# Reordering VectorE's work around the mixing of a hybrid retention and gating block

**Profiler page.** The page is one execution under the profiler, slowest core; times in us unless marked ns, Lnnn a source line. Parts: engine busy times, 40 slices in busy tenths (PEclk is TensorE's granted clock), DMA queues, the critical chain, the costliest instruction groups (busy, mean ns, idle before and its releaser), DMA issues.

```text
span 3119.2 us, 47734 instructions; the slowest of 8 cores (3094.9 to 3119.2 us)
## 1 busy us (share of the span) xinstructions
PE 2951.4 (95%) x14736; PEld 1418.5 (45%) x15024; DVE 1924.9 (62%) x3990; ACT 1153.0 (37%) x1742; POOL 429.1 (14%) x451
## 2 busy tenths in 40 slices
PE   7899998999999999999999999999999999999995
PEld 3444444444444444444444444444444445444442
DVE  4557565575665666656675665766657665566744
ACT  2424244342443424434244342434434244342322
POOL 1112121020200102011020110202011020110201
PEclk9999999999999999999999999999999999999997
DMA  9998889776563635546354463634536354364531
GB/s 187 190 173 216 182 200 240 191 205 190 184 221 135 231 136 176 177 149 230 133 188 169 142 224 136 227 132 163 202 145 231 136 180 174 140 227 142 185 123 67
DMA packets 82759, 552.15 MB, mean 177 GB/s; under 512 B 9426, under 2 KB 9426, under 8 KB 22100
## 3 DMA queue, kind: packets, MB, share of 16 engines
q1 hardware_dynamic: 65524, 439.46, 40.2%
q0 software_dynamic: 16992, 109.62, 17.3%
HBM read 566.38 MB, written 58.72 MB: 200 GB/s over the span
## 4 chain that ended last, share of the span: by engine, by line
PE 69%; DVE 14%; issue 7%; DMA 6%; POOL 1%; ACT 1%; DVEq 0%; SPq 0%; ACTq 0%; POOLq 0%
PE bank L362 28%; PE bank L352 13%; PE bank L459 7%; PE bank L387 7%; PE bank L446 6%; DMA wsc<-ring 2%; DVE sv L773 2%; DMA ring<-wall 2%; PE bank L468 2%; DVE Xr L712 1%; DVE Fp L730 1%; DMA ring<-wsc 1%; DVE Fp L731 1%; POOL st_sv L1016 1%; DVE qxT L746 1%
## 5 line engine op out<-in xcount | busy, mean ns | idle before, releaser
L352 PE MATMUL bank<-ring,hT 128*128 128x512 bf16 x3504 | 786.3, 381 | 22.2 <-DMA ring<-wsc 9.0
L362 PE MATMUL bank<-hT,ring 128*128 128x512 bf16 x3488 | 776.3, 379 | 7.6 <-DMA ring<-wall 1.7
L352 PEld LDWEIGHTS bank<-ring,hT 128*128 128x128 bf16 x3584 | 350.1, 98 | 439.5 <-issue 29.6
L362 PEld LDWEIGHTS bank<-hT,ring 128*128 128x128 bf16 x3584 | 347.8, 98 | 411.1 <-issue 2.4
L557 ACT ACTIVATE SQ<-Xr 128x512 bf16<-128x512 f32 x256 | 161.2, 630 | 602.2 <-DVE Xr L892 520.0
L1011 POOL TENSOR_TENSOR Xr<-Xr,F 128x512 f32<-128x512 f32 x128 | 165.4, 1296 | 869.3 <-DVE F L719 869.2
L459 PE MATMUL bank<-hT,ring 128*128 128x512 bf16 x992 | 243.1, 381 | 6.9 <-DVE hT L706 4.8
L362 PE MATMUL bank<-gu,ring 128*128 128x512 bf16 x992 | 236.0, 380 | 7.8 <-DMA ring<-wall 3.8
L362 PE MATMUL bank<-retT,ring 128*128 128x512 bf16 x1008 | 233.9, 380 | 0.8
L387 PE MATMUL bank<-hT,ring 128*128 128x512 bf16 x1008 | 227.7, 382 | 6.7 <-DVE hT L698 5.9
L446 PE MATMUL bank<-mergedT,ring 128*128 128x512 bf16 x1008 | 225.3, 379 | 5.7 <-DVE mergedT L885 4.9
(11 more groups left out here) (88 smaller groups left out, 3424.9 us busy)
## 6 DMA issues: line engine op xcount, KB each, us to landing
ring<-wsc SPq DMA_DIRECT2D x316, 1024.0 KB, 5.9
ring<-wall POOLq DMA_DIRECT2D x68, 1024.0 KB, 13.4
Fp<-xt SPq DMA_DIRECT2D x64, 512.0 KB, 5.7
Xr<-xt SPq DMA_DIRECT2D x32, 1024.0 KB, 14.2
out<-Xr POOLq DMA_DIRECT2D x32, 1024.0 KB, 9.3
wsc<-ring SPq DMA_DIRECT2D x24, 1024.0 KB, 10.6
cs<-cstab SPq DMA_DIRECT2D x16, 896.0 KB, 6.2
pT<-pt POOLq DMA_DIRECT2D x16, 256.0 KB, 7.7
```

The costliest lines, as they stand in the source:

```text
L352: ins = h.matmul(o, lhsT=hv[:, kt, chunk(c)], rhs=w[:, kt, :], start=(kt == 0), stop=(kt == 7))
L362: ins = h.matmul(o, lhsT=w[:, kt, chunk(m)], rhs=src[:, kt, :], start=(kt == 0), stop=(kt == 7))
```

**Starting point.**

| what | value |
|---|---|
| median of 3 runs | 3118.28 us (3116.28 to 3122.9) |
| the profiled execution's own time | 3120.77 us |
| its span, slowest core (all cores) | 3119.2 us (3094.9 to 3119.2) |
| TensorE matmuls busy | 2951.4 us, 95% |
| VectorE busy | 1924.9 us, 62% |
| ScalarE busy | 1153.0 us, 37% |
| GpSimd busy | 429.1 us, 14% |
| granted TensorE clock, both dies | 0.983 |

**Computes.**

```python
h = rms_norm(x, g_mixer)                       # x: (16, 4096, 1024) float32
q, k, v, ret_gate, su, sv, sgu_gate, merge_ret, merge_sgu = split(h @ w_in)
# A: retention in chunks of 128, 4 heads, q and k rotated
scores = (q k^T) * decay;  inner = scores v
state  = k^T (v * zeta) + gamma^128 * state;  cross = (q * xi) state_before
ret = unit_norm(inner + cross) * silu(ret_gate)
# B: spatial gating in chunks of 128, 4 groups
sgu = gelu(su) * (W_s unit_norm(gelu(sv)) + b) * silu(sgu_gate)
merged = sigmoid(merge_ret) * (ret @ w_ret_out) + sigmoid(merge_sgu) * (sgu @ w_sgu_out)
x = x + merged @ w_out
x = x + sigmoid(rms_norm(x, g_ple) @ w_ple_gate) * (p @ w_ple_proj)
return rms_norm(x, g_final)
```

**Patch.** VectorE's result products (root and out_piece of the stage before) and q_xi move from in front of v's norm to behind the mixing products, where the result products alternate with the square sums of the next stage. v's norm is split: each chunk's statistics are aggregated, and the norm follows one chunk behind. In the retention, the statistics of a chunk come in front of the state update. GpSimd's stores of the result and SyncE's reload of Xr move behind the projections that follow. The mixing's constants are made in stage 0 behind k's rotation. The last stage's result is stored in eight pieces on two queues and not in two halves on one.

```diff
--- before.py
+++ after.py
@@ -248,6 +248,7 @@
         x_in = sems("x_in", 4)
         xr_in = sems("xr_in", 2)
         xr_out = sems("xr_out", 2)
+        last_even, last_odd = sems("last_even", 4), sems("last_odd", 4)
         p_in = sems("p_in", 2)
         cs_in = sem("cs_in")
         ring_in = sems("ring_in", NRING)
@@ -631,6 +632,8 @@
                         if hf == 0:
                             h.wait_ge(k_roped, 4 * s + c + 1)
                         evict(("sv", s, c, hf), Fp[:, c, half(hf)], AF.Gelu)
+                if s == 0:
+                    h.wait_ge(const_dve, 6)
                 for dt in range(8):
                     if dt >= 2:
                         h.wait_ge(gated, 8 * s + dt - 1)
@@ -772,12 +775,15 @@
                 h.wait_ge(*evac("sv", s, c, hf))
                 h.bn_stats(out=sv12[:, c, hf * 6:(hf + 1) * 6], in_=Fp[:, c, half(hf)]).then_inc(sv_stats, 1)
 
-            def sv_norm(s, c):
+            def sv_aggr_(s, c):
                 i = 4 * s + c
                 h.wait_ge(sv_stats, 8 * s + c + 5)
                 h.bn_aggr(out=st_sv[:, c, 0:2], in_=sv12[:, c, :].rearrange("p (a b) -> p a b", a=2, b=6)).then_inc(sv_aggr, 1)
                 h.wait_ge(sv_aggr, i + 1)
                 h.tensor_scalar(out=st_sv[:, c, 2:3], in0=st_sv[:, c, 1:2], scalar1=GN_EPS, scalar2=None, op0=ALU.add).then_inc(sv_eps, 1)
+
+            def sv_norm(s, c):
+                i = 4 * s + c
                 h.wait_ge(sv_rstd, i + 1)
                 if s > 0 and c == 0:
                     h.wait_ge(*full("rk", s - 1, 3, 1))
@@ -807,6 +813,18 @@
                 kr = [U[("rr", s, c, 0)][0], U[("rr", s, c, 1)][0]]
                 kk = [U[("rk", s, c, 0)][0], U[("rk", s, c, 1)][0]]
                 par = c % 2
+                src = [bank[kr[hd // 2]][:, (hd % 2) * 256:(hd % 2 + 1) * 256] for hd in range(4)]
+                h.wait_ge(*full("rr", s, c, 1))
+                for hd in range(4):
+                    ins = h.bn_stats(out=rt24[:, par, hd * 6:(hd + 1) * 6], in_=src[hd])
+                ins.then_inc(rt_stats, 1)
+                h.wait_ge(rt_stats, i + 1)
+                for hd in range(4):
+                    ins = h.bn_aggr(out=st_mv[:, c, 2 * hd:2 * hd + 2], in_=rt24[:, par, hd * 6:(hd + 1) * 6].unsqueeze(1))
+                ins.then_inc(rt_aggr, 1)
+                mv2 = st_mv[:, c].rearrange("p (h t) -> p h t", h=4, t=2)
+                h.wait_ge(rt_aggr, i + 1)
+                h.tensor_scalar(out=st_rs[:, c, 0:4], in0=mv2[:, :, 1], scalar1=GN_EPS, scalar2=None, op0=ALU.add).then_inc(ret_eps, 1)
                 if s % 8 == 0 and c == 0:
                     h.wait_ge(state_zero, 2 * (s // 8) + 2)
                 for hd in range(4):
@@ -820,17 +838,6 @@
                 h.wait_ge(*evac("rk", s, c, 0))
                 h.wait_ge(*evac("rk", s, c, 1))
                 h.tensor_copy(out=state_bf[:], in_=state32[:]).then_inc(state_done, 1)
-                src = [bank[kr[hd // 2]][:, (hd % 2) * 256:(hd % 2 + 1) * 256] for hd in range(4)]
-                for hd in range(4):
-                    ins = h.bn_stats(out=rt24[:, par, hd * 6:(hd + 1) * 6], in_=src[hd])
-                ins.then_inc(rt_stats, 1)
-                h.wait_ge(rt_stats, i + 1)
-                for hd in range(4):
-                    ins = h.bn_aggr(out=st_mv[:, c, 2 * hd:2 * hd + 2], in_=rt24[:, par, hd * 6:(hd + 1) * 6].unsqueeze(1))
-                ins.then_inc(rt_aggr, 1)
-                mv2 = st_mv[:, c].rearrange("p (h t) -> p h t", h=4, t=2)
-                h.wait_ge(rt_aggr, i + 1)
-                h.tensor_scalar(out=st_rs[:, c, 0:4], in0=mv2[:, :, 1], scalar1=GN_EPS, scalar2=None, op0=ALU.add).then_inc(ret_eps, 1)
                 h.wait_ge(*evac("rg", s, c, 0))
                 h.wait_ge(*evac("rg", s, c, 1))
                 if c == 0:
@@ -891,26 +898,28 @@
                 h.wait_ge(*full("d", s, m))
                 h.tensor_tensor(out=Xr[:, m, :], in0=bank[k][:], in1=Xr[:, m, :], op=ALU.add).then_inc(bank_evac[k], 1)
 
+            def mixing_constants():
+                h.wait_ge(ws_in, 16)
+                h.tensor_tensor(out=v3(wsT[:], 4, 128), in0=v3(wsp[:, W_WST:W_END], 4, 128),
+                                in1=wsp[:, W_MASK:W_WST].unsqueeze(1).to_broadcast([128, 4, 128]), op=ALU.mult).then_inc(const_dve, 1)
+                h.wait_ge(bs_in, 16)
+                h.tensor_copy(out=hi2, in_=bs2).then_inc(const_dve, 1)
+                h.wait_ge(const_dve, 2)
+                h.tensor_copy(out=hi2f, in_=hi2).then_inc(const_dve, 1)
+                h.wait_ge(const_dve, 3)
+                h.tensor_tensor(out=lo2f, in0=bs2, in1=hi2f, op=ALU.subtract).then_inc(const_dve, 1)
+                h.wait_ge(const_dve, 4)
+                h.wait_ge(const_pool, 3)
+                h.tensor_copy(out=brow[0:2, :], in_=lo2f).then_inc(const_dve, 1)
+                h.wait_ge(const_dve, 5)
+                h.tensor_copy(out=brow[0:1, :], in_=hi2[0:1, :]).then_inc(const_dve, 1)
+
             h.wait_ge(gpk_in, 16)
             for m in range(1, 8):
                 add_square("a", 0, m)
             root("a", 0)
             for m in range(8):
                 h_piece(0, m)
-            h.wait_ge(ws_in, 16)
-            h.tensor_tensor(out=v3(wsT[:], 4, 128), in0=v3(wsp[:, W_WST:W_END], 4, 128),
-                            in1=wsp[:, W_MASK:W_WST].unsqueeze(1).to_broadcast([128, 4, 128]), op=ALU.mult).then_inc(const_dve, 1)
-            h.wait_ge(bs_in, 16)
-            h.tensor_copy(out=hi2, in_=bs2).then_inc(const_dve, 1)
-            h.wait_ge(const_dve, 2)
-            h.tensor_copy(out=hi2f, in_=hi2).then_inc(const_dve, 1)
-            h.wait_ge(const_dve, 3)
-            h.tensor_tensor(out=lo2f, in0=bs2, in1=hi2f, op=ALU.subtract).then_inc(const_dve, 1)
-            h.wait_ge(const_dve, 4)
-            h.wait_ge(const_pool, 3)
-            h.tensor_copy(out=brow[0:2, :], in_=lo2f).then_inc(const_dve, 1)
-            h.wait_ge(const_dve, 5)
-            h.tensor_copy(out=brow[0:1, :], in_=hi2[0:1, :]).then_inc(const_dve, 1)
             for s in range(nst):
                 nxt = s + 1 < nst
                 if s > 0:
@@ -934,24 +943,30 @@
                     k_mul(s, c)
                     k_add(s, c - 1)
                 k_add(s, NCH - 1)
-                if s > 0:
-                    root("f", s - 1)
-                    for m in range(8):
-                        out_piece(s - 1, m)
+                if s == 0:
+                    mixing_constants()
                 for c in range(NCH):
                     sv_st(s, c, 0)
-                for hd in range(4):
-                    q_xi(s, hd)
                 for c in range(NCH):
                     sv_st(s, c, 1)
-                    sv_norm(s, c)
+                    sv_aggr_(s, c)
+                    if c >= 1:
+                        sv_norm(s, c - 1)
+                sv_norm(s, NCH - 1)
                 for dt in range(8):
                     sg(s, dt)
                 for dt in range(8):
                     mix(s, dt)
+                if s > 0:
+                    root("f", s - 1)
+                for m in range(8):
+                    if s > 0:
+                        out_piece(s - 1, m)
+                    if nxt and m >= 1:
+                        add_square("a", s + 1, m)
+                for hd in range(4):
+                    q_xi(s, hd)
                 if nxt:
-                    for m in range(1, 8):
-                        add_square("a", s + 1, m)
                     root("a", s + 1)
                     for m in range(8):
                         h_piece(s + 1, m)
@@ -1053,12 +1068,9 @@
                 for c in range(NCH):
                     h.wait_ge(k_roped, 4 * s + c + 1)
                     h.tensor_tensor(out=kz[:, c, :], in0=hp_k(c), in1=ZFm, op=ALU.mult).then_inc(kz_done, 1)
-                if s > 0:
-                    for hf in range(2):
-                        store(s - 1, hf)
-                behind(s, B_SV)
                 for c in range(NCH):
                     sv_root(s, c)
+                behind(s, B_SV)
                 behind(s, B_SV + 1)
                 if s % 8 == 0:
                     if s > 0:
@@ -1066,7 +1078,12 @@
                         h.wait_ge(*full("rr", s - 1, 3, 1))
                     h.memset(state32[:], 0.0).then_inc(state_zero, 1)
                     h.memset(state_bf[:], 0.0).then_inc(state_zero, 1)
-                for b in range(B_SG, B_MR0):
+                for b in range(B_SG, B_V + 1):
+                    behind(s, b)
+                if s > 0:
+                    for hf in range(2):
+                        store(s - 1, hf)
+                for b in range(B_V + 1, B_MR0):
                     behind(s, b)
                 load_p(s)
                 if s == 0:
@@ -1079,10 +1096,11 @@
             s = nst - 1
             for m in range(8):
                 x2_piece(s, m)
-            for hf in range(2):
-                store(s, hf)
```

(18 more changed lines are left out.)

**Effect.** Change in run time: -1.5%.

The changed kernel takes 3076.02 us (median of four runs) against 3120.59 us for the kernel before, measured beside it; the ratio is 0.9853, 95% interval 0.9831 to 0.9875. The profiled span of the slowest core fell from 3119.2 to 3076.3 us, by 42.9 us. Runs in which one half of the chip ran at a lower granted clock, such as one of the changed kernel's four at 3228.99 us (the median of its other three is 3074.24 us), are left out of every ratio and of the times listed with the experiments.

What follows compares the result with a forecast made beforehand. TensorE, busy for 95% of the span, was taken as the bound, so only its waits could be won. 40.6 + 4 + 1.5 + 6 = 52 us, less a few, about 50 us: 3068 us, range 3056 to 3086 us.

Steps and rivals of the forecast that it cites:

- the gap at the mixing would vanish: Ahead of the mixing matmuls: TensorE's wait, some 3 us a stage, should vanish, giving 40.6 us from 620 us on.
- the clock might be granted less: Whole kernel: a lower granted clock, together with crowding transfers, takes a few us off the 52 us sum.
- the retention statistics in front of the state would cost nothing: Retention: state delayed about 2 us, but its next matmuls come 7 us later; 1 to 2 us of waits go.
- The first stages: Before 620 us: 4 us counted of the 16.1 us wait, since weight-converting stages run into the weight transfers.
- The end: After the last product: result pieces start some 3 us earlier and on two queues, giving 6 us.
- The strongest way to the other side: Output projection: late result store and residual reload make TensorE wait over 3 us a stage, 3130 us; slower: 0.03.

**Why the prediction was right in direction and range, and what it missed.**

**Main cause.** TensorE was the limit, and in every stage the mixing held it up, because VectorE finished v's norm, and so the gate products behind it, late. In the steady stages (the eleven from the fifth mixing on, in which no weights are converted any more) TensorE waited 2.8 to 4.2 us ahead of each mixing and then passed through it at the pace of ScalarE's late evictions. With the result products and q times xi moved behind the mixing and nothing else (but the stores and reloads that belong to them), these eleven stages fell from 2074.2 to 2018.0 us, by 5.1 us each; the whole change brought them to 2036.4 us only, since it also put the retention statistics in front of the state update. With the statistics alone put back, the steady stages took 2018.1 us and the kernel's span was 3046.1 us against 3076.3 us.

**That the gap at the mixing would vanish: right, but its term was too small.** The gap was sized by the waits that the profile lists, 40.6 us from 620 us on. All of them went. In the steady stages alone the moved products gave 56.2 us, where the list has 35.9 us: each group of the mixing needs a bank that a late eviction frees, so the mixing itself took 5.3 to 5.8 us in place of 3.5 us, mostly in pieces that no list of waits shows.

**That the clock might be granted less: wrong in sign, and worth next to nothing.** Behind a wait of 2.78 us the granted clock was 0.80 and 0.63 in two windows of 3 us; with the gap gone it stays at 1.00. But this lower clock was no cost of its own: the evictions set the pace of the mixing either way. Four stages of the kernel before took 751.7 us on a core where the clock fell at all four mixings, and 751.6 us on a core where it fell at none; over all eight cores, with seven to ten falls each, the eleven steady stages took 2073.9 to 2076.0 us, so the falls can hardly be worth more than some 2 us of the 56.2 us. The Trainium skill, page "TensorE: Matmul & The Clock Gate", section "HAM oscillation — how this bites in real kernels", tells of matmuls that start at the lower clock after a wait, and books half of the time at that clock as lost. The traces agree on the fall and not on the loss: booked that way it would be 1.7 us a mixing, and the four stages show 0.1 us for four. With v's norm one chunk behind as the only edit, waits of at most 1.4 us remained and the clock did not fall at any of the eleven mixings; that edit gave 31.7 us in the steady stages.

**That the retention statistics in front of the state would cost nothing: this step failed.** The argument looked at the state's next reader, the next chunk's matmuls 7 us later, and it was right about them: no TensorE wait on them is listed. It did not look at what else the state update does: it frees the PSUM bank that a merge gate needs as its second group behind the chunk. That wait, 0.5 to 0.9 us three times a stage, cost 18.3 us in the eleven steady stages, and sums to 24.7 us over the span. With that edit alone the kernel before became slower, 3142.6 against 3114.8 us, ratio 1.0091 (1.0072 to 1.0110). The Trainium skill, page "Perfetto Trace Analysis", section "Matmuls", advises rotating PSUM banks so that the evacuation of one overlaps the next group's matmuls; here four banks go round, and with the update 2.4 us behind its matmuls, where it was 0.8 us, the overlap ran out.

**The first stages: forecast 4 us, and the slowest cores show 2.9 us.** They are made of two parts. Up to the first mixing the slowest core gained 7.5 us (92.2 to 84.7 us): GpSimd's root for v's norm used to stand behind a weight load that waited 11.06 us for a DMA, and the change puts the root in front. This is read from the traces; no run moved the root alone. From the first mixing to the fifth the slowest core took 4.6 us longer than before (789.9 against 785.3 us). The waits ahead of the mixing went there too, but TensorE's waits for weights rose from 23.1 to 39.3 us over its span. That loss belongs to the choice of the slowest core: the median core took 771.3 us, against 776.3 us. The cores of a kernel differ by 16 to 26 us in this stretch in five of the six kernels. With products, stores and reloads moved alone it took 773.0 us on the slowest core, so these are not the cause of a loss; why more is waited for weights in the changed kernel stays open.

**The end: right in kind, too large.** 6 us were forecast from storing the last result in pieces, 2.2 us came. The prediction took the two last stores to keep the kernel running to 3119.2 us, but no data moves after about 3110 us; a remainder without transfers is there after the change too (none from 3070 us to the end at 3076.3 us), and pieces can't shorten it.

**The strongest way to the other side** (the later reload of the residual starves the output projection) did not happen: neither trace has a TensorE wait on Xr's load.

The sum: 56.2 us at the mixing less 18.3 us on the state is 37.9 us for the steady stages (measured 37.8 us); with 7.5, -4.6 and 2.2 us, 42.9 us. That the forecast of 50 us came near the measured 44.6 us is partly luck: the gap was undersized by some 20 us in the steady stages, and the cost in the retention that was put at nothing, 18.3 us there, nearly cancelled that.

**What to carry to other kernels.**

Before an instruction is put in front of another, list every semaphore that the other one raises, bank releases included, and find the earliest waiter of each, not only the reader of its data. Size a gap by the whole passage, from the last matmul ahead of it to the first one behind the slow work, and not by its listed waits (35.9 of 56.2 us here). A lower granted clock inside such a passage is not to be added on top: first see what sets the pace there, and compare a core or a stage where the clock did not fall. And where two parts of a change close the same gap, each alone may give much or all of it (31.7 and 56.2 us of 56.2 us here), so their gains do not add.

**What the runs showed of the hardware.**

- TensorE's clock fell to 1.2 GHz for a short stretch behind single waits of 2.8 to 4.2 us in otherwise busy stages, at ten of eleven mixings on one core (granted clock 0.83 over 10 us) and at seven on another; it stayed at 2.4 GHz behind one wait of 3.14 us, so the length of the wait alone does not decide it. Broken into waits of at most 1.4 us, the same place kept 2.4 GHz at all eleven mixings.
- The lower clock cost some 0.1 us in four stages, since another engine's evictions set the pace there (751.7 us with it, 751.6 us without).
- After the last transfer of the kernel before, by about 3110 us, some 9 us of the span passed with no instruction that counts as busy and no DMA:

```profile
3105.00:3110.00 5.00, 0.00 (x0) 0.00 (x0) 0.00 (x0) 0.00 (x0) 0.53 (x1) 0.50 0.77 318
3110.00:3115.00 5.00, 0.00 (x0) 0.00 (x0) 0.00 (x0) 0.00 (x0) 0.00 (x0) 0.50 0.00 0
```
